# The last expert slot of each layer, computed by halves of the inner channels

## The chip, the cores and the metric

The kernel runs on one core of a Trainium2 chip. Its time is the device time of one execution in microseconds (us). Before the change it is 1138.62 us, the median of three runs (1137.08 to 1139.25). Five engines work side by side: TensorE (PE in the profile; its weight loads are shown apart as PEld), VectorE (DVE), ScalarE (ACT), GpSimd (POOL) and SyncE (SP), which issues most transfers. An engine takes its instructions in program order and waits on semaphores for the others. PSUM, into which PE writes, has eight banks of 512 float32 columns for each of 128 partitions.

## The reference, cut to what matters

Two layers work on 1024 tokens of 1024 channels. The first mixes tokens by a Fourier transform, the second by a gated convolution. After the mixer of each layer a router gives every token two of 16 experts, and the token's update is the weighted sum of what these two return:

```python
for e in range(N_EXPERTS):
    he = jax.nn.silu(h @ w_gate[e]) * (h @ w_up[e])
    y = y + comb[:, e:e + 1] * (he @ w_down[e])
x = x + g2 * y
```

`w_gate[e]` and `w_up[e]` are 1024 by 256, `w_down[e]` is 256 by 1024. The 256 columns of `he` are called the inner channels here.

## The kernel before, in words

**Slots.** The 2048 pairs of token and expert of a layer are sorted by expert and padded into slots of 128 rows, each with one expert. How many slots are used is only known at run time; the program ends a layer through a chain of branches, and whichever branch is taken runs `slot` for all but two slots, `closing` for the last but one, `last` for the last and `drain` after it. The two layers use 46 slots in all.

**One slot.** GpSimd gathers 128 rows of tokens (`gather`). PE transposes them (`transposes`), ACT and DVE split the result into a rounded part XTH and a rest XTL. The experts' weights are split in the same way into WH and WL, and WDH and WDL. `gate_up_chunks` makes gate and up in one bank, the gate in columns 0 to 255 and the up part in columns 256 to 511, from 8 chunks of 128 channels with three products each (XTH by WH, XTH by WL, XTL by WH): 24 matmuls of 512 columns. ACT takes the SiLU of the gate (`gate`, into SG), DVE multiplies by the up part (`gated`, into HE), PE transposes both halves of HE into bank 3 (`hidden_transposes`). The down projection (`down`) then adds two parts in banks 4 and 5: inner channels 128 to 255 as plain float32 (HETF by the second half of the raw weights), and inner channels 0 to 127 as three rounded products (HETH by WDH, HETH by WDL, HETL by WDH). DVE weights the rows (`y_evac`, 1024 columns in one instruction, into YO) and GpSimd scatters them to DRAM with an add (`scatter`).

**Order.** Nothing is scheduled: each engine's order is the order in which the code of that engine is written. In `slot` the down projection of an earlier slot stands between the stages of a later one, so PE has other work while ACT and DVE finish a stage. In `last` nothing later is left to stand there.

**What follows the last slot.** In the second layer the last scatter (`drain`, line 706) ends the program. It waits for its rows and for the scatter before it to have landed (`y_scattered`). In the first layer the last slot's rows don't go through DRAM: `last_rows` weights them into YL by halves, ACT rounds them (YLH), DVE makes the rest (YLL), and `last_sums` on PE puts them in token order with one-hot matmuls. The other slots' sums come back from DRAM: GpSimd raises `rest_scattered` (line 712) when the scatter of the last slot but one has landed, SP then loads eight tiles X of 128 tokens (line 608), and `summed` on DVE (line 1663) adds the two, tile by tile, waiting for the sums on PE and for the load of that tile. After the fifth tile come the norm of the first four tiles (`normed`), the transposes of the next mixer and its matmuls.

Of the kernel before, what the change touches and what calls it, by code (L numbers as in the profile page):

```python
# [23 lines left out]
P = 128  # L24
SEQ, D = 1024, 1024
NT = SEQ // P
NC = D // P
BANK = 512
# [99 lines left out]
def backbone(nc, x, c, w_ada, b_ada, norm_mix, norm_ffn, fourier_w_out, conv_w_in, conv_w, conv_w_out,  # L128
# [4 lines left out]
    ds = bass.ds  # L133
# [212 lines left out]
    last_scattered, rest_scattered = sem("last_scattered"), sem("rest_scattered")  # L346
    yl_ready, yl_high, yl_low, last_mm, x_summed = (sem(n) for n in ("yl_ready", "yl_high", "yl_low", "last_mm", "x_summed"))
    x_back = [sem(f"x_back{i}") for i in range(4, NT)]
# [412 lines left out]
    def _(act):  # L761
# [103 lines left out]
        for layer in range(2):  # L865
# [146 lines left out]
            def last(s):  # L1012
                hidden_high(s - 1)
                xt_high(s)
                down_high(s, down_loaded(s))
                gate(s)
                hidden_high(s)

# [36 lines left out]
            if layer == 0:  # L1055
# [8 lines left out]
                for h in range(2):  # L1064
                    half = slice(h * BANK, (h + 1) * BANK)
                    act.wait_ge(yl_ready, h + 1)
                    nc.scalar.activation(YLH[:, half], YL[:, half], ACT.Copy).then_inc(yl_high, 1)
                high(0, 0, 1, None)
# [91 lines left out]
    def _(dve):  # L1160
# [178 lines left out]
        for layer in range(2):  # L1339
# [255 lines left out]
            def last_rows(s):  # L1595
                dve.wait_ge(yd_mm, s + 1)
                for h in range(2):
                    half = slice(h * BANK, (h + 1) * BANK)
                    V.scalar_tensor_tensor(out=YL[:, half], in0=bank(4 + h), scalar=WOF[:, s:s + 1], in1=G2[:, half],
                                           op0=ALU.mult, op1=ALU.mult).then_inc(yl_ready, 1)  # L1600
                for h in range(2):
                    half = slice(h * BANK, (h + 1) * BANK)
                    dve.wait_ge(yl_ready, h + 1)
                    dve.wait_ge(yl_high, h + 1)
                    V.tensor_tensor(YLL[:, half], YL[:, half], YLH[:, half].bitcast(f32),
                                    ALU.subtract).then_inc(yl_low, 1)
# [25 lines left out]
            def last(s):  # L1632
                at = expert_of(s)
                het_split(s - 1)
                xt_low(s)
                y_evac(s - 1, 1 - s % 2)
                down_low(s, at)
                if layer == 0:
                    token_marks(s)
                gated(s, s % 2)  # L1640
                het_split(s)
                if layer:
                    y_evac(s, s % 2)
                else:
                    last_rows(s)
# [16 lines left out]
            def summed(m):  # L1662
                dve.wait_ge(last_mm, m + 1)
                dve.wait_ge(home_in(m), home_count(m, 1))
                V.tensor_tensor(X[:, m, :], X[:, m, :], bank(sum_bank(m), 2), ALU.add).then_inc(x_summed, 1)
# [149 lines left out]
    def _(pe):  # L1815
# [195 lines left out]
        for layer in range(2):  # L2011
# [176 lines left out]
            def last(s):  # L2188
# [4 lines left out]
                down_of(s - 1, before)  # L2193
                gate_up(s, s % 2)
                pe.wait_ge(he_ready, s + b0 + 1)
                hidden_transposes(s, s % 2)
                down_of(s, at)

            def last_sums(m):
                if m >= 4:  # L2200
                    pe.wait_ge(x_summed, (1, 2, 3, 7)[m - 4])
                for i, part in enumerate((YLH, YLL)):
                    for h in range(2):
                        if m == 0:
                            pe.wait_ge((yl_high, yl_low)[i], h + 1)
                        ins = T.matmul(bank(sum_bank(m) + h), ONEHOT[:, m, :], part[:, h * BANK:(h + 1) * BANK],
                                       start=i == 0, stop=i == 1)
                ins.then_inc(last_mm, 1)

# [133 lines left out]
```

## Time and profile before

| what | us |
|---|---|
| median of three runs | 1138.62 (1137.08 to 1139.25) |
| the profiled execution | 1137.65 |
| its span, from the first to the last instruction | 1135.9 |
| outside the span | 1.75 |
| PE busy | 1072.3 (94% of the span) |
| DVE busy | 803.0 (71%) |
| ACT busy | 476.0 (42%) |
| mean granted TensorE clock | 0.982 |

Read the table with the chain of waits beside it: busy time says which engine is full on average, and the chain says, stretch by stretch, which work the end of the program waited for. For the end of a layer the average says little; there the timeline of each engine is to be read.

### The profile page before, as it was taken

To read this page: it belongs to the slowest core of one execution; us is meant where nothing else is said; L and a number is where in the kernel's file an instruction comes from. 1 tells how busy PE (TensorE), PEld (TensorE's weight loads), DVE (VectorE), ACT (ScalarE), POOL (GpSimd) and SP (SyncE) were. 2 spreads that over 40 slices of the span, in tenths; PEclk is the share of its full clock that TensorE was granted. 3 is DMA by queue.
4 is the path that set the end of the run, shared out by engine and by line. 5 is a ranking of instruction groups with operands and counts; after the bars stand their busy time and mean duration, and the time that the engine had idled before them with its cause. 6 is when DMAs were issued, how large, how long until landed. Compare 5 with 4: busy or idle time off the path is not lost.

```text
span 1135.9 us, 14919 instructions
## 1 busy us (share of the span) xinstructions
PE 1072.3 (94%) x4735; PEld 791.5 (70%) x4735; DVE 803.0 (71%) x975; ACT 476.0 (42%) x673; POOL 169.4 (15%) x131
## 2 busy tenths in 40 slices
PE   4999999899999999689999999999999899999994
PEld 2554447577777777468888888878887577776772
DVE  5886997888888888666434434454574888997892
ACT  6211134366766664561111111142232466666651
POOL 2102021122223322200000000000000122222231
PEclk9989999999999999899999999999999999999998
DMA  9877749687988975713733223313133898998853
GB/s 363 322 281 295 279 169 408 244 269 207 292 293 272 357 228 133 250 38 112 277 130 111 93 75 127 129 40 146 74 130 137 332 325 265 341 343 264 257 121 47
DMA packets 81441, 243.65 MB, mean 215 GB/s; under 512 B 9440, under 2 KB 34232, under 8 KB 72124
## 3 DMA queue, kind: packets, MB, share of 16 engines
q1 hardware_dynamic: 62436, 188.88, 44.1%
q0 software_dynamic: 17344, 48.30, 16.6%
q10 hardware_dynamic: 1560, 5.26, 1.3%
q8 instruction: 46, 0.75, 0.3%
q14 instruction: 55, 0.45, 0.1%
HBM read 216.19 MB, written 40.89 MB: 226 GB/s over the span
## 4 chain that ended last, share of the span: by engine, by line
PE 79%; DVE 11%; DMA 4%; issue 3%; ACT 3%; POOL 0%; DVEq 0%; ACTq 0%; POOLq 0%
PE PS L2138 22%; PE PS L2007 8%; PE PS L2152 7%; PE PS L2293 7%; PE PS L2294 7%; PE PS L2297 7%; PE PS L2158 6%; PE PS L2119 4%; DVE ACC L1225 3%; PE PS L1859 3%; DMA WAE<-in_w_ada_dram 2%; PE PS L1821 2%; PE PS L2022 1%; ACT SQ L775 1%; DMA SLAB<-in_w_ada_dram 1%
## 5 line engine op out<-in xcount | busy, mean ns | idle before, releaser
L1481 DVE TENSOR_TENSOR WL<-RAW,WH 128x1024 fp32r<-128x1024 f32 x184 | 216.4, 1217 | 2.2 <-ACT WH L970 1.9
L970 ACT ACTIVATE WH<-RAW 128x1024 fp32r x176 | 176.4, 1053 | 32.9 <-issue 19.7
L2138 PE MATMUL PS<-WH,XTH 128*128 128x512 f32 x368 | 147.1, 400 | 3.3 <-issue 2.1
L2138 PE MATMUL PS<-WH,XTL 128*128 128x512 f32 x368 | 144.0, 391 | 0.0
L2293 PE MATMUL PS<-HTH,WINH 128*128 128x512 f32 x368 | 143.3, 389 | 0.3 <-DVE WINL L1659 0.3
L2138 PE MATMUL PS<-WL,XTH 128*128 128x512 f32 x368 | 143.5, 390 | 0.0
L2294 PE MATMUL PS<-HTL,WINH 128*128 128x512 f32 x368 | 143.2, 389 | 0.0
L2297 PE MATMUL PS<-HTH,WINL 128*128 128x512 f32 x368 | 113.3, 389 | 0.0
L2152 PE MATMUL PS<-WDR,HETF 128*128 x184 | 88.7, 605 | 4.6 <-issue 2.3
L1574 DVE SCALAR_TENSOR_TENSOR YO<-PS,WOF,ROWS 128x1024 f32<-128x1024 f32 x45 | 57.8, 1283 | 36.9 <-PE PS L2158 33.2
L2138 PEld LDWEIGHTS PS<-WH,XTH 128*128 128x128 f32 x368 | 69.2, 188 | 19.0 <-issue 3.1
L1225 DVE SCALAR_TENSOR_TENSOR ACC<-WA,SC,ACC 128x1024 f32<-128x1024 f32 (+1 forms) x56 | 71.8, 1282 | 12.3 <-DMA WA<-in_w_ada_dram 8.9
L2293 PEld LDWEIGHTS PS<-HTH,WINH 128*128 128x128 f32 x368 | 69.0, 188 | 15.1 <-DVE WINL L1659 0.7
L2138 PEld LDWEIGHTS PS<-WH,XTL 128*128 128x128 f32 x368 | 69.1, 188 | 14.7
L2294 PEld LDWEIGHTS PS<-HTL,WINH 128*128 128x128 f32 x368 | 69.1, 188 | 14.3
L2297 PEld LDWEIGHTS PS<-HTH,WINL 128*128 128x128 f32 x368 | 69.1, 188 | 14.3
L2138 PEld LDWEIGHTS PS<-WL,XTH 128*128 128x128 f32 x368 | 69.3, 188 | 13.2
L680 POOL DMA_INDIRECT XG<-h_dram,TOKI x46 | 51.6, 1121 | 157.6 <-PE PS L2119 100.8
L1062 ACT ACTIVATE WINH<-WINR 128x1024 fp32r<-128x1024 f32 x24 | 25.4, 1060 | 114.7 <-DMA WINR<-in_conv_w_in_dram 114.7
L1659 DVE TENSOR_TENSOR WINL<-WINR,WINH 128x1024 fp32r<-128x1024 f32 x24 | 29.3, 1222 | 53.9 <-ACT WINH L1062 53.8
L1559 DVE TENSOR_TENSOR XTL<-PS,XTH 128x1024 fp32r<-128x1024 f32 x44 | 53.8, 1224 | 18.9 <-ACT XTH L955 17.7
L670 POOL DMA_DIRECT2D out_dram<-X x8 | 4.4, 547 | 386.5 <-DVE X L1300 386.5
(264 smaller groups left out, 1811.2 us busy)
## 6 DMA issues: line engine op xcount, KB each, us to landing
RAW<-in_moe_w_gate_dram SPq DMA_DIRECT2D x32, 1024.0 KB, 8.3
RAW<-in_moe_w_up_dram SPq DMA_DIRECT2D x32, 1024.0 KB, 11.7
WDR<-in_moe_w_down_dram SPq DMA_DIRECT2D x32, 1024.0 KB, 10.2
WA<-in_w_ada_dram SPq DMA_DIRECT2D x28, 1024.0 KB, 7.7
WAE<-in_w_ada_dram SPq DMA_DIRECT2D x12, 1024.0 KB, 9.1
WINR<-in_conv_w_in_dram SPq DMA_DIRECT2D x24, 512.0 KB, 3.7
SLAB<-in_w_ada_dram SPq DMA_DIRECT2D x8, 1024.0 KB, 12.0
X<-x_dram SPq DMA_DIRECT2D x16, 512.0 KB, 5.7
```

Of the source, the lines that this page charges most:

```text
L970: nc.scalar.activation(piece_of(WH[par], i), raw_piece(at, i), ACT.Copy).then_inc(w_high, 1)
L1225: ins = V.scalar_tensor_tensor(out=dst, in0=WA_ALL[par][:, k, :], scalar=SC[:, at:at + 1], in1=dst, op0=ALU.mult, op1=ALU.add)
L1481: V.tensor_tensor(piece_of(WL[par], i), raw_piece(e, i), piece_of(WH[par], i).bitcast(f32), ALU.subtract).then_inc(w_low, 1)
L1559: V.tensor_tensor(XTL[:].rearrange("p c n -> p (c n)"), bank(0, 2), XTH[:].rearrange("p c n -> p (c n)").bitcast(f32), ALU.subtract).then_ ...
L1574: V.scalar_tensor_tensor(out=YO[par][:], in0=bank(4, 2), scalar=WOF[:, ds(s, 1)], in1=G2, op0=ALU.mult, op1=ALU.mult).then_inc(yo_ready, 1)
L2007: ins = T.matmul(bank(b + h), z[m % 2][:, ch, :], w[:, ch, h * BANK:(h + 1) * BANK], start=ch == 0 and i == 0, stop=ch == NC - 1 and i == 2)
L2138: ins = T.matmul(bank(2), x[:, ch, :], w[par][:, :, ch, :], start=ch == 0 and i == 0, stop=ch == NC - 1 and i == 2)
L2152: T.matmul(bank(4 + h), HETF[:], W[:, h * BANK:(h + 1) * BANK], start=True, stop=False)
L2158: ins = T.matmul(bank(4 + h), x[:], w[:, h * BANK:(h + 1) * BANK], start=False, stop=i == 2)
L2293: T.matmul(bank(b), WINH[par][:, ch, :], HTH[:, ch, cols], start=ch == 0, stop=False)
L2294: T.matmul(bank(b), WINH[par][:, ch, :], HTL[:, ch, cols], start=False, stop=False)
L2297: ins = T.matmul(bank(b), WINL[par][:, ch, :], HTH[:, ch, cols], start=False, stop=ch == NC - 1)
```

## The change

In `last`, and nowhere else, the work is cut by halves of the inner channels.

- PE makes gate and up for inner channels 128 to 255 first, into bank 6, and then those for 0 to 127, into bank 7: 48 matmuls of 256 columns in the place of 24 of 512.
- ACT and DVE make HE of channels 128 to 255 while PE is in the second half. PE transposes it three chunks ahead of the end of that half, and ACT evacuates it as HETF.
- After the second half PE runs the float32 part of the down projection for bank 4, then the transpose of the other half of HE, then the float32 part for bank 5, and then the three rounded products bank by bank.
- Each bank is signalled on its own (`part_mm`, `yd_mm`), and DVE weights the rows of bank 4 while PE is in bank 5. In the first layer `last_rows` had halves already, but waited for both banks ahead of the first.
- Semaphores: `part_mm` (PE), `part_dve` and `part_act` take the places of `last_mm`, `yl_ready` and `yl_high`, and count the new steps too.

The core of the difference (the semaphores' renaming and the layer's own counts are in the functions printed above):

```diff
@@ ACT, last
-                gate(s)
-                hidden_high(s)
+                act.wait_ge(part_mm, 11 * layer + 1)
+                act.wait_ge(he_ready, s + b)
+                nc.scalar.activation(SG[:, P:2 * P], bank(6)[:, 0:P], ACT.Silu).then_inc(part_act, 1)
+                act.wait_ge(part_mm, 11 * layer + 2)
+                nc.scalar.activation(HETF[:], bank(3)[:, P:2 * P], ACT.Copy).then_inc(het_full, 1)
+                act.wait_ge(gu_mm, s + (b + 1))
+                nc.scalar.activation(SG[:, 0:P], bank(7)[:, 0:P], ACT.Silu).then_inc(silu_g, 1)
+                act.wait_ge(he_tr, s + (b + 1))
+                nc.scalar.activation(HETH[:], bank(2)[:, 0:P], ACT.Copy).then_inc(het_high, 1)
...
@@ DVE, last_rows
-                dve.wait_ge(yd_mm, s + 1)
+                for h in range(2):
+                    if h == 0:
+                        dve.wait_ge(part_mm, 3)
+                    else:
+                        dve.wait_ge(yd_mm, s + 1)
+                    half = slice(h * BANK, (h + 1) * BANK)
+                    V.scalar_tensor_tensor(out=YL[:, half], in0=bank(4 + h), scalar=WOF[:, s:s + 1], in1=G2[:, half],
+                                           op0=ALU.mult, op1=ALU.mult).then_inc(part_dve, 1)
...
@@ DVE, last
+                he = HE[s % 2]
+                dve.wait_ge(part_act, 3 * layer + 1)
+                V.tensor_tensor(he[:, P:2 * P], SG[:, P:2 * P], bank(6)[:, P:2 * P], ALU.mult).then_inc(part_dve, 1)
                 if layer == 0:
                     token_marks(s)
-                gated(s, s % 2)
-                het_split(s)
+                dve.wait_ge(silu_g, s + (b + 1))
+                V.tensor_tensor(he[:, 0:P], SG[:, 0:P], bank(7)[:, P:2 * P], ALU.mult).then_inc(he_ready, 1)
+                dve.wait_ge(het_high, s + (b + 1))
+                V.tensor_tensor(HETL[:], bank(2)[:, 0:P], HETH[:].bitcast(f32), ALU.subtract).then_inc(het_low, 1)
                 if layer:
-                    y_evac(s, s % 2)
+                    dve.wait_ge(y_added, s + (b - 1))
+                    for h in range(2):
+                        half = slice(h * BANK, (h + 1) * BANK)
+                        if h == 0:
+                            dve.wait_ge(part_mm, 14)
+                        else:
+                            dve.wait_ge(yd_mm, s + (b + 1))
+                        ins = V.scalar_tensor_tensor(out=YO[s % 2][:, half], in0=bank(4 + h), scalar=WOF[:, ds(s, 1)],
+                                                     in1=G2[:, half], op0=ALU.mult, op1=ALU.mult)
+                    ins.then_inc(yo_ready, 1)
...
@@ PE, last
-                gate_up(s, s % 2)
...
+                def inner_half(f, chunks):
+                    for ch in chunks:
+                        if ch % 2 == 0:
+                            pe.wait_ge(w_low, s * PIECES + (b0 * PIECES + ch // 2 + 1))
+                        for i, (x, w) in enumerate(((XTH, WH), (XTH, WL), (XTL, WH))):
+                            ins = T.matmul(bank(7 - f)[:, 0:2 * P], x[:, ch, :], w[s % 2][:, :, ch, f * P:(f + 1) * P],
+                                           start=ch == 0 and i == 0, stop=ch == NC - 1 and i == 2)
+                    return ins
+
+                inner_half(1, range(NC)).then_inc(part_mm, 1)
+                inner_half(0, range(NC - 3))
+                pe.wait_ge(part_dve, 3 * layer + 1)
+                T.transpose(bank(3)[:, P:2 * P], HE[s % 2][:, P:2 * P], ident).then_inc(part_mm, 1)
+                inner_half(0, range(NC - 3, NC)).then_inc(gu_mm, 1)
...
+                T.matmul(bank(4), HETF[:], W[:, 0:BANK], start=True, stop=False)
                 pe.wait_ge(he_ready, s + b0 + 1)
-                hidden_transposes(s, s % 2)
-                down_of(s, at)
+                T.transpose(bank(2)[:, 0:P], HE[s % 2][:, 0:P], ident).then_inc(he_tr, 1)
+                T.matmul(bank(5), HETF[:], W[:, BANK:2 * BANK], start=True, stop=False)
...
+                for h in range(2):
+                    for i, (x, w) in enumerate(((HETH, WDH), (HETH, WDL), (HETL, WDH))):
+                        ins = T.matmul(bank(4 + h), x[:], w[:, h * BANK:(h + 1) * BANK], start=False, stop=i == 2)
+                    ins.then_inc((part_mm, yd_mm)[h], 1)
```

How PE's order moves at the end of the second layer's last slot, first before (WDR is the raw down weight, K the identity, HE the inner channels):

```order
L2138 MATMUL PS<-WH_103,XTL 128x512
L2145 MATMUL PS<-K,HE_117 128x128 [waits he_ready]
L2152 ISA [waits het_full,yo_ready]
L2152 MATMUL PS<-WDR_102,HETF 128x512
L2158 MATMUL PS<-WDH,HETH 128x512 [waits wd_low,het_low,het_high]
L2158 MATMUL PS<-WDL,HETH 128x512 x2
L2158 MATMUL PS<-WDH,HETL 128x512 x2
```

Both transposes, and all of the down projection, stand behind the wait for HE. The same place now:

```order
L2228 MATMUL PS<-WH_103,XTL 128x256
L2235 MATMUL PS<-K,HE_117 128x128 [waits part_dve]
...
L2240 ISA [waits het_full,yo_ready]
L2240 MATMUL PS<-WDR_102,HETF 128x512
L2242 MATMUL PS<-K,HE_117 128x128 [waits he_ready]
L2243 MATMUL PS<-WDR_102,HETF 128x512
L2249 MATMUL PS<-WDH,HETH 128x512 [waits wd_low,het_low,het_high]
L2249 MATMUL PS<-WDL,HETH 128x512
L2249 MATMUL PS<-WDH,HETL 128x512
```

One transpose has moved into the gate and up matmuls, and half of the float32 part stands ahead of the wait for the rest of HE; the three rounded products now end one bank before they begin the next. On DVE the same slot's end was this:

```order
L1548 TENSOR_TENSOR HE_117<-SG,PS 128x256 [waits silu_g]
L1540 TENSOR_TENSOR HETL<-PS,HETH 128x128 [waits het_high,het_full]
L1574 SCALAR_TENSOR_TENSOR YO_112<-PS,WOF,ROWS 128x1024 [waits y_added,yd_mm]
```

and is this now, where YO are the weighted rows:

```order
L1650 TENSOR_TENSOR HE_117<-SG,PS 128x128 [waits part_act]
L1654 TENSOR_TENSOR HE_117<-SG,PS 128x128 [waits silu_g]
L1656 TENSOR_TENSOR HETL<-PS,HETH 128x128 [waits het_high]
L1665 SCALAR_TENSOR_TENSOR YO_112<-PS,WOF,ROWS 128x512 [waits part_mm,y_added]
L1665 SCALAR_TENSOR_TENSOR YO_112<-PS,WOF,ROWS 128x512 [waits yd_mm]
```

The first product of HE no longer stands behind the whole gate, and the first half of the rows behind one bank only.

## Rows read from the trace of the kernel before

**Rows 1.** The page: the span, and the shares of the chain by engine.

```profile
span 1135.9 us, 14919 instructions
...
PE 79%; DVE 11%; DMA 4%; issue 3%; ACT 3%; POOL 0%; DVEq 0%; ACTq 0%; POOLq 0%
```

**Rows 2.** Chain of waits, second layer's end: start us, us, what.

```profile
1093.76 1.72 PE PS L2152 x4
...
1111.30 5.45 PE PS L2138 x24
...
1116.77 0.39 ACT SG L995
...
1117.19 0.43 DVE HE L1548
...
1118.14 0.29 ACT HETF L974
1118.43 0.25 issue
1118.68 1.98 PE PS L2152 x4
1120.65 1.41 PE PS L2158 x6
...
1122.09 1.29 DVE YO L1574
...
1124.32 1.54 POOL out_dram L691
```

**Rows 3.** Timeline there: start us, us, engine, line, operation [idle before <-releaser].

```profile
1111.13 0.39 PE L2138 MATMUL PS<-WH,XTH 128*128 128x512 f32 x1
...
1116.35 0.39 PE L2138 MATMUL PS<-WH,XTL 128*128 128x512 f32 x1
...
1117.67 0.44 PE L2145 MATMUL PS<-K,HE 128*128 128x128 f32 x2 [0.93 <-DVE HE L1548]
...
1118.69 0.29 DVE L1540 TENSOR_TENSOR HETL<-PS,HETH 128x128 fp32r<-128x128 f32 x1 [1.08 <-ACT HETH L975]
```

**Rows 4.** Scatters of the second layer: timeline, landing of that one, landing of seven.

```profile
1114.95 1.54 POOL L691 DMA_INDIRECT out_dram<-YO,TOKI  x1 [5.82 <-DMA out_dram<-YO,TOKI]
...
DMA to landing us min/median/max: 6.0/6.0/6.0
...
DMA to landing us min/median/max: 5.0/6.5/7.2
```

**Rows 5.** Timeline from the first layer's last slot on, PE and DVE.

```profile
449.30 0.39 PE L2138 MATMUL PS<-WH,XTH 128*128 128x512 f32 x1
451.99 1.28 DVE L1591 SCALAR_TENSOR_TENSOR ONEHOT<-K,TOKF 128x1024 fp32r<-128x1024 f32 x1
460.25 1.41 DVE L1599 SCALAR_TENSOR_TENSOR YL<-PS,WOF,ROWS 128x512 f32<-128x512 f32 x2 [3.11 <-PE PS L2158]
461.72 0.50 PE L2206 MATMUL PS<-YLH,ONEHOT 128*128 128x512 f32 x1 [1.51 <-ACT YLH L1067]
469.30 0.70 PE L2206 MATMUL PS<-YLH,ONEHOT 128*128 128x512 f32 x2 [1.29 <-issue]
470.50 1.22 DVE L1665 TENSOR_TENSOR X<-X,PS 128x1024 f32<-128x1024 f32 x1 [1.08 <-PE PS L2206]
```

**Rows 6.** Line 608, the fifth load of X alone: its issue and its landing.

```profile
L608 SPq DMA_DIRECT2D X<-x_dram x1: 1095/1095/1095, 461.0 to 461.0; - x1
...
DMA to landing us min/median/max: 8.5/8.5/8.5
```

**Rows 7.** Timeline, matmuls of few columns with a weight load each.

```profile
201.40 0.90 PE L2090 MATMUL PS<-BOTH,ONER 128*128 128x112 f32 x7
213.16 1.97 PE L2110 MATMUL PS<-SLOTW,ROWHOT 128*128 128x64 f32 x16
1105.52 1.05 PE L2119 MATMUL PS<-K,XG 128*128 128x128 f32 x8
```

**Rows 8.** One stretch: PE, PEld, DVE, ACT, POOL busy, granted clock, DMA share, GB/s.

```profile
478.00:480.00 2.00, 1.96 (x8) 1.49 (x8) 1.94 (x4) 2.00 (x4) 0.00 (x0) 0.50 0.89 170
```

More of the change, by code:

```diff
@@ L346, in backbone @@
     last_scattered, rest_scattered = sem("last_scattered"), sem("rest_scattered")
-    yl_ready, yl_high, yl_low, last_mm, x_summed = (sem(n) for n in ("yl_ready", "yl_high", "yl_low", "last_mm", "x_summed"))
+    part_dve, part_act, yl_low, part_mm, x_summed = (sem(n) for n in ("part_dve", "part_act", "yl_low", "part_mm", "x_summed"))
     x_back = [sem(f"x_back{i}") for i in range(4, NT)]
@@ L1065, in _ @@
                     half = slice(h * BANK, (h + 1) * BANK)
-                    act.wait_ge(yl_ready, h + 1)
-                    nc.scalar.activation(YLH[:, half], YL[:, half], ACT.Copy).then_inc(yl_high, 1)
+                    act.wait_ge(part_dve, h + 2)
+                    nc.scalar.activation(YLH[:, half], YL[:, half], ACT.Copy).then_inc(part_act, 1)
                 high(0, 0, 1, None)
@@ L1595, in last_rows @@
             def last_rows(s):
-                dve.wait_ge(yd_mm, s + 1)
+                for h in range(2):
[6 more added lines that the diff above has]
+                                           op0=ALU.mult, op1=ALU.mult).then_inc(part_dve, 1)
                 for h in range(2):
                     half = slice(h * BANK, (h + 1) * BANK)
[L1599 to L1604, printed above, removed]
+                    dve.wait_ge(part_dve, h + 2)
+                    dve.wait_ge(part_act, h + 2)
                     V.tensor_tensor(YLL[:, half], YL[:, half], YLH[:, half].bitcast(f32),
@@ L1662, in summed @@
             def summed(m):
-                dve.wait_ge(last_mm, m + 1)
+                dve.wait_ge(part_mm, m + 4)
                 dve.wait_ge(home_in(m), home_count(m, 1))
@@ L2193, in last @@
                 down_of(s - 1, before)
-                gate_up(s, s % 2)
-                pe.wait_ge(he_ready, s + b0 + 1)
-                hidden_transposes(s, s % 2)
-                down_of(s, at)
+                pe.wait_ge(xt_act, s + (b0 + layer + 2))
+                pe.wait_ge(xt_dve, s + (b0 + layer + 2))
+                if layer == 0:
+                    pe.wait_ge(cols_ready, 1)
+                def inner_half(f, chunks):
[11 more added lines that the diff above has]
+                inner_half(0, range(NC - 3, NC)).then_inc(gu_mm, 1)
+                pe.wait_ge(yo_ready, s + b0)
+                pe.wait_ge(het_full, s + (b0 + 1))
+                W = down_part(at, 1)
+                T.matmul(bank(4), HETF[:], W[:, 0:BANK], start=True, stop=False)
+                pe.wait_ge(he_ready, s + b0 + 1)
+                T.transpose(bank(2)[:, 0:P], HE[s % 2][:, 0:P], ident).then_inc(he_tr, 1)
+                T.matmul(bank(5), HETF[:], W[:, BANK:2 * BANK], start=True, stop=False)
+                pe.wait_ge(het_high, s + (b0 + 1))
+                pe.wait_ge(het_low, s + (b0 + 1))
+                pe.wait_ge(wd_low, s + (b0 + 1))
+                for h in range(2):
+                    for i, (x, w) in enumerate(((HETH, WDH), (HETH, WDL), (HETL, WDH))):
+                        ins = T.matmul(bank(4 + h), x[:], w[:, h * BANK:(h + 1) * BANK], start=False, stop=i == 2)
+                    ins.then_inc((part_mm, yd_mm)[h], 1)
             def last_sums(m):
```

4 lines of the change are left out of this document (2 added, 2 removed).

## The prediction

> **What bounds the kernel now.** I read the page first: PE ends 79% of the chain of waits [rows 1], so time is won where PE stands still or where something else ends the chain. The change touches only the last slot of each layer, so I then read the chain in order of time at the second layer's end [rows 2]. The reader is to see a ladder there: gate and up on PE, then SiLU (ACT), product (DVE), transposes (PE), HETF (ACT), float32 part and rounded products (PE), rows (DVE), scatter (GpSimd), each behind the one before. The timeline of the engines [rows 3] gives the clock times: PE is idle for 0.93 us ahead of the transposes, and from the end of gate and up to the end of the rows, 1122.09 + 1.29 = 1123.38, it is one engine at a time. Last come the two places where the time won has to go through: the scatter before the last [rows 4], and, in the first layer, the sums behind the last slot [rows 5] with the loads that they meet [rows 6].
>
> **The change part by part, second layer.** All times from the first gate matmul, 1111.13 [rows 3]. Before: SiLU at 5.64, product at 6.06, transposes at 6.54, float32 part at 7.55, rounded products done and rows begun at 10.96, rows done at 12.25 [rows 2, 3].
>
> *Gate and up.* 24 matmuls of 512 columns start 5.22/23 = 0.227 us apart [rows 3]. No row shows a 256-column matmul of this kind. From below: half, 0.114. From above: weight load and stream one after the other. A load with hardly any columns behind it bounds the load: 16 matmuls of 64 columns take 1.97, and without the tail of the last (about 0.28: the 0.39 of one with 512 columns, less half of 0.227) (1.97 - 0.28)/15 = 0.113; seven of 112 columns and fewer, and eight of 128, give the same to a few ns [rows 7]. So 0.113 + 0.114 = 0.227 each. I take 0.12: at 512 columns a load of 0.113 is plainly hidden, since its sum with the stream would not fit into 0.227, and at 256 both are equally long, so that the load still just fits beside the stream; the few ns are for what doesn't halve. So 48 x 0.12 + 0.11 (the transpose in between) = 5.87 in the place of 5.45: a price of 0.42, and the SiLU of the second half starts at 6.06.
>
> A rule of the Trainium skill speaks against that. By "TensorE: Matmul & The Clock Gate" (Part 3, The mechanism: what overlaps and what doesn't) a weight load runs beside a matmul in flight only where the two use different row groups; here all use all rows. By it the upper end, 0.227, would hold, and 48 of them would take 10.9. The 512-column rows disagree with it: at 0.227 with a load of 0.113 each there is no room for the two in a row.
>
> *First half, beside PE.* Its last matmul ends at 24 x 0.12 + 0.16 = 3.04. SiLU of 128 columns: I take 0.28 from HETF, the same shape [rows 2] (the 256-column one is 0.39); product of 128: 0.29 from HETL [rows 3]. With hand-overs of 0.03 to 0.05 HE's half is there at 3.73. PE asks for it after 39 matmuls, at 4.68: a cover of 0.95. If it is gone, nine gate matmuls stand behind the wait, and all that follows with them. HETF is ready at 5.3, before PE's matmuls end. In the first layer the 1.28 of ONEHOT [rows 5] stands on DVE behind this product, from 3.7 to 5.0, clear of the next at 6.4.
>
> *Second half.* SiLU 6.06 to 6.34, product to 6.67. PE has the first float32 pair meanwhile: four take 1.72 where PE is full [rows 2], so 0.86, from 5.87 to 6.73. Transpose at 6.73, read by ACT 0.30 later, HETH to 7.3, HETL to 7.63: the rounded products may start at 7.68. Beside this PE has the second pair; with the 0.25 of issue that the chain shows ahead of that part after a wait [rows 2] it runs from 7.0 to 7.86. So these 0.6 us of ACT and DVE are covered, and PE is late, not HETL.
>
> *End.* Three products of 0.227 for bank 4: event at 7.86 + 0.68 + 0.17 = 8.71; three more: 9.39. Rows by halves are 1.41/2 = 0.70 apart [rows 5]: 8.75 and 9.45, done at 10.2. Against 12.25 that is 2.05 earlier.
>
> *Through the scatter.* It also waits for the one before: issued at 1114.95, landed after 6.0 [rows 4], at 1120.95. The rows are now done at 1111.13 + 10.2 = 1121.33, so the rows still decide, by 0.4. The 0.94 to the scatter and all behind it are unchanged. Second layer: **-2.05**. If that landing takes the longest of the seven, 7.2 [rows 4], it ends at 1122.15 and 0.8 of the gain is lost.
>
> **First layer.** Up to bank 4's event the same: YL begins at 8.75 in the place of 460.25 - 449.30 = 10.95, 2.2 earlier, and the rounding, the rests and the first sum on PE (461.72) with it [rows 5]. But the sums meet the loads of X, which start when the scatter of the slot before has landed; the change doesn't touch that. The fifth tile is issued at 461.0 and lands 8.5 later, at 469.5 [rows 6]; DVE adds it at 470.50, waiting for PE [rows 5]. So what is late next is the load: 470.50 - 469.5 = 1.0. The norm of the first four tiles stands behind this addition on DVE, and PE's next transposes behind the norm, so the whole program moves by that. PE's own sums have time: 2.2 earlier even its break of 1.29 ahead of the fifth tile's sums [rows 5] lies ahead of the load's end. First layer: **-1.0**, between -0.3 (the load lands 0.7 later) and -2.2 (it lands 1.2 earlier).
>
> One thing I leave at nothing: the granted clock was 0.50, the 1.2 GHz level, from 478 to 480 [rows 8], while PE did the next transposes and sums. PE is idle ahead of that; the idle time gets longer, as the sums end earlier and their successors move less. At 1.2 GHz already, this can hardly cost, and could give back up to some 1 us (half of PE's 1.96 busy there).
>
> **Sum.** 2.05 + 1.0 = 3.05 from the profiled execution: 1137.65 - 3.05 = 1134.6. That execution is 0.97 below the median of the runs; from the median, 1138.62 - 3.05 = **1135.6**.
>
> **The rivals.**
> *Both layers pay in full.* The fifth load lands early enough, or the clock comes back after it: 2.05 + 2.2 = 4.25, 1134.4. For it: eight loads share the DMA engines, and one landing is a number of one execution. Against: the start of the loads hangs on a scatter that doesn't move.
> *The gain is half lost in waits on transfers.* The fifth load 0.5 later, the last scatter held by the one before (half of the 0.8), or 0.13 for a matmul (0.5 in the second layer): each takes 0.4 to 0.5, and two or three together leave about 1.7, 1136.9. For it: 0.4 of cover at the scatter, and landings spread by over 2 us [rows 4].
> *The weight loads are not hidden at 256 columns: slower.* Place: the 48 matmuls. At 0.227 they take 48 x 0.107 = 5.1 more than I count; the second layer then loses 5.1 - 2.05 = 3.1 and the first 5.1 - 2.2 = 2.9, as its sums come behind the loads: 1144.6. It decides from 2.05/48 = 0.043 above 0.12, that is from 0.163 a matmul on. For it: load and stream are equally long here, with nothing to spare. Against: loads are hidden at 512 columns, and at 128 columns and fewer eight, seven or sixteen matmuls keep the pace of the load alone [rows 7]. The rule of the Trainium skill told above would have this rival come true.
> *The change doesn't do what it says*, because PE waits in the middle for the first half of HE: that takes a chain of 3.7 grown by over 0.95, for which no row speaks; it is in the second rival.
>
> **How the numbers follow.** Forecast 0.50, first rival 0.14, second 0.27, third 0.09. The forecast's own range is 1134.9 to 1136.3. The range, 1133.6 to 1138.2, takes in the first two rivals with the unknown of the clock (down to 1133.6) and the case where the first layer gives 0.3 and the second hardly anything; the third is left out. A measurement of this kernel can tell 0.2%, 2.3 us, from no change: 1136.3 is the line. Forecast (nearly all) and first rival lie below it, 0.62; the second and the forecast's upper edge are no change, 0.30; the third is slower, 0.08.
>
> **What would show it.** In the profile after: 256-column matmuls 0.12 apart; the one transpose in their midst without idle time ahead of it; SiLU of the second half about 6.1 after the first gate matmul; the products of bank 4 done at 8.7 and the rows done at 10.2; the last scatter bound by DVE, not by a landing; in the first layer YL begun 2.2 earlier, but the fifth addition bound by a DMA and only 1.0 earlier against the start of the slot. Wrong it is if matmuls are 0.16 or more apart, if the last scatter's idle time ends with the landing of the one before, or if the fifth addition still waits for PE.

## The result, and the profile after

The changed kernel takes 1142.95 us (median of six runs, 1140.48 to 1143.92) against 1138.36 of the kernel before beside it (six runs): a ratio of 1.0048, interval 1.0032 to 1.0064. The forecast was 1135.6. It is 4.6 us slower where 3 us faster were expected, and outside the range. The execution profiled below is the fastest of the six (1140.48), and its span is 2.5 longer than that of the profile before, so the profiles show 2.5 of the 4.6.

The page of the changed kernel, span and shares of the chain (before: [rows 1]):

```profile
span 1138.4 us, 15019 instructions
...
PE 64%; DMA 13%; DVE 12%; issue 7%; ACT 3%; POOL 0%; POOLq 0%; SPq 0%; DVEq 0%; ACTq 0%
```

PE has lost share to DMA and to "issue", which is time in which an engine waited for nothing that the profile shows. To see where, I cut both spans at the transposes of XG, the first work of PE in each slot (us, rounded):

| | to the first slot | slots of layer 1, first to last | between | slots of layer 2 | from its last slot to the end |
|---|---|---|---|---|---|
| before | 217.9 | 225.8 | 452.6 | 209.2 | 30.3 |
| after | 218.0 | 232.5 | 452.2 | 206.1 | 29.6 |

The two parts that hold the new last slots (the third and the fifth) got 0.4 and 0.7 shorter. The loss is in slots that the change doesn't touch: 6.7 us in the first layer, against 3.1 won in the second. A slot there takes 9.7 us. In the changed kernel those from slots 16, 17 and 19 take 12.3, 12.0 and 11.4. PE's timeline there (start, us, operation, idle before):

```profile
372.54 0.94 PE L2143 MATMUL PS<-K,XG 128*128 128x128 f32 x7
375.08 0.27 PE L2143 MATMUL PS<-K,XG 128*128 128x128 f32 x1 [1.59 <-issue]
375.97 1.55 PE L2176 MATMUL PS<-WDR,HETF 128*128 x3 [0.62 <-issue]
...
396.82 1.16 PE L2143 MATMUL PS<-K,XG 128*128 128x128 f32 x8 [2.12 <-issue]
...
418.01 1.16 PE L2143 MATMUL PS<-K,XG 128*128 128x128 f32 x8 [1.56 <-issue]
```

PE stops between the seventh and the eighth of eight like transposes, and nothing that the profile shows ends the stop. The same place in the kernel before has none; but that kernel has such a stop of its own, in slot 14 of the second layer:

```profile
372.29 1.05 PE L2119 MATMUL PS<-K,XG 128*128 128x128 f32 x8
...
1033.79 2.07 PE L2152 MATMUL PS<-WDR,HETF 128*128 x2 [2.34 <-issue]
```

Up to its rows the last slot itself does what was forecast. The changed kernel's second layer (before: [rows 2 to 4]):

```profile
1114.44 0.28 PE L2228 MATMUL PS<-WH,XTH 128*128 128x256 f32 x1
1114.55 0.28 PE L2228 MATMUL PS<-WL,XTH 128*128 128x256 f32 x1
...
1119.11 0.27 PE L2235 MATMUL PS<-K,HE 128*128 128x128 f32 x1
...
1120.44 1.54 POOL L691 DMA_INDIRECT out_dram<-YO,TOKI  x1 [5.59 <-DMA out_dram<-YO,TOKI]
1120.49 0.28 ACT L1022 ACTIVATE SG<-PS 128x128 f32<-128x128 f32 x1 [0.79 <-PE PS L2228]
1123.25 1.41 DVE L1665 SCALAR_TENSOR_TENSOR YO<-PS,WOF,ROWS 128x512 f32<-128x512 f32 x2 [1.14 <-PE PS L2249]
1127.53 1.54 POOL L691 DMA_INDIRECT out_dram<-YO,TOKI  x1 [5.55 <-DMA out_dram<-YO,TOKI]
```

The matmuls of 256 columns are 0.12 apart, the transpose in their midst has no idle time ahead of it, the SiLU of the second half starts 6.05 after the first gate matmul, and the rows are done 10.22 after it (12.25 before). But the last scatter waits for the landing of the one before and not for the rows: they are ready at 1124.66 and it starts 2.9 later, where 0.94 was the distance before.

### The profile page after: what moved, and what is told of

The parts are those of the page before. It is cut to its first block, busy times and chain, and to the rows that moved or that the text cites. A ratio compares the mean times of both kernels' runs of the same rounds, so it can differ in the third digit from the quotient of the medians.

```text
span 1138.4 us, 15019 instructions
## 1 busy us (share of the span) xinstructions
PE 1073.6 (94%) x4783; PEld 794.1 (70%) x4783; DVE 803.3 (71%) x978; ACT 476.4 (42%) x675; POOL 174.9 (15%) x131
## 4 chain that ended last, share of the span: by engine, by line
PE 64%; DMA 13%; DVE 12%; issue 7%; ACT 3%; POOL 0%; POOLq 0%; SPq 0%; DVEq 0%; ACTq 0%
PE PS L2162 14%; DMA out_dram<-YO,TOKI 10%; PE PS L2031 8%; PE PS L2346 7%; PE PS L2347 7%; PE PS L2350 7%; PE PS L2176 4%; PE PS L2182 4%; DVE ACC L1232 3%; PE PS L1883 3%; PE PS L2143 2%; PE PS L1845 2%; DMA WAE<-in_w_ada_dram 2%; ACT SQ L775 1%; PE PS L2046 1%
## 5 line engine op out<-in xcount | busy, mean ns | idle before, releaser
L2162 PE MATMUL PS<-WH,XTH 128*128 128x512 f32 x352 | 140.8, 400 | 3.4 <-issue 2.1
L2162 PE MATMUL PS<-WH,XTL 128*128 128x512 f32 x352 | 137.8, 391 | 0.0
L2162 PE MATMUL PS<-WL,XTH 128*128 128x512 f32 x352 | 137.3, 390 | 0.0
L2176 PE MATMUL PS<-WDR,HETF 128*128 x176 | 83.2, 595 | 2.3 <-ACT HETF L974 1.2
L1232 DVE SCALAR_TENSOR_TENSOR ACC<-WA,SC,ACC 128x1024 f32<-128x1024 f32 (+1 forms) x56 | 71.8, 1282 | 12.3 <-DMA WA<-in_w_ada_dram 8.9
L2162 PEld LDWEIGHTS PS<-WH,XTH 128*128 128x128 f32 x352 | 66.1, 188 | 18.9 <-issue 3.2
L2162 PEld LDWEIGHTS PS<-WH,XTL 128*128 128x128 f32 x352 | 66.1, 188 | 14.0
L2162 PEld LDWEIGHTS PS<-WL,XTH 128*128 128x128 f32 x352 | 66.2, 188 | 12.5
```

The lines of the kernel that those rows point to most:

```text
L1232: ins = V.scalar_tensor_tensor(out=dst, in0=WA_ALL[par][:, k, :], scalar=SC[:, at:at + 1], in1=dst, op0=ALU.mult, op1=ALU.add)
L2162: ins = T.matmul(bank(2), x[:, ch, :], w[par][:, :, ch, :], start=ch == 0 and i == 0, stop=ch == NC - 1 and i == 2)
L2176: T.matmul(bank(4 + h), HETF[:], W[:, h * BANK:(h + 1) * BANK], start=True, stop=False)
```

## The experiments

Three theories at first. **A**: a step of the ending in PE's program is a branch; the body with the closing and the last slot stands right behind the test and is jumped over until its step comes. The change makes each of these bodies 49 instructions longer in the first layer (337 for 288, as built: 24 more matmuls with a weight load each, and a wait) and 48 in the second. PE waits for instructions because it jumps further. **B**: the new last slot or its collisions cost the time. **C**: any shift of the code's place does it. A fourth, D, came out of the first eight runs.

**Long code that is not executed, and short code that is not executed.** The first run puts 256-column matmuls into the bodies that this input jumps over, in the kernel before; the second puts the short last slot of before into them, in the changed kernel.

```
-                gate_up(s, s % 2)
+                if taken:
+                    gate_up(s, s % 2)
+                else:
...
+                            for i, (x, w) in enumerate(((XTH, WH), (XTH, WL), (XTL, WH))):
+                                ins = T.matmul(bank(7 - f)[:, 0:2 * P], x[:, ch, :], w[s % 2][:, :, ch, f * P:(f + 1) * P],
+                                               start=ch == 0 and i == 0, stop=ch == NC - 1 and i == 2)
...
-                    last(2 * i - 1)
+                    last(2 * i - 1, i == 12 - layer)
```

> The kernel before, with one thing of the change: in the branches of the ending that this input does not take, TensorE's last slot has the 48 matmuls of 256 columns instead of the 24 of 512. The branches that are taken stay as they were, so every instruction executed is that of before. Theory A (the longer bodies that TensorE jumps over at each step of the ending make it wait for its instructions): slower than before by 4 to 9 us, 1142.5 to 1147.5, with idle put down to issue ahead of the transposes of XG in slots 14 to 23. Theory B (the new last slot itself, its loads of X and its scatter cost the time): same as before, within 0.2%. Theory C (any shift of the code's place changes the waits, whichever way): anywhere, no sign expected.

Measured: 1149.41, ratio 1.0096 (1.0072 to 1.0119), 1.9 above A's range. Slots of the first layer 234.9, of the second 211.4. What PE waited for from 340 to 440 (line, releaser, us in total, times, longest):

```profile
PE PS L2119 <- issue: 4.0, 2, 2.2
PE PS L2152 <- issue: 2.8, 1, 2.8
```

Every executed instruction is that of before, so B can't be the whole of it.

```
-                    last(2 * i - 1)
+                    (last if i == 12 - layer else last_short)(2 * i - 1)
```

> The changed kernel, but in the branches that this input does not take TensorE's last slot is the short one of before; the two branches that are taken (one in each layer) are the changed ones. Theory A: the waits ahead of the last slot go back to those of before and the last slot's own gain shows: faster than before by 1.5 to 4 us, 1134.5 to 1137. Theory B: like the changed kernel, 1142 to 1144. Theory C: no sign expected.

Measured: 1134.35, ratio 0.9966 (0.9950 to 0.9982), just below A's range. This looks like the forecast's gain, but it isn't: its parts are 217.0, 225.7, 453.0, 207.7 and 30.1. The waits of the changed kernel are gone from the first layer. Against the kernel before, next to nothing is won behind the last slots in this profile: of its 2.5, 1.5 lie in the second layer's slots, where the kernel before has its own wait, and 0.9 ahead of the first slot, where the two run the same code.

**The place alone.** Increments of a semaphore that nobody waits for, at the start of PE's program:

```
+        for _ in range(48):
+            pe.sem_inc(win_free, 1)
```

> The kernel before, with 48 increments of a semaphore that nobody waits for at the start of TensorE's program: all of its later code stands 48 instructions further on, and no branch is longer. Theory A: same as before, within 0.2% (the 48 take under 2 us while TensorE has nothing to do). Theory C: differs from before by over 2 us, either way. Theory B says nothing of it: same.

Measured: 1133.96, ratio 0.9967 (0.9954 to 0.9979). Faster by 3.5 us with more instructions. A is refuted in its plain form. The slots take 225.5 in the first layer and 206.5 in the second, where the changed kernel has 206.1; so another place alone gives nearly all of the 3.1 that the changed kernel won there. The same on the changed kernel, and 128 on the kernel before:

> The changed kernel, with 48 increments of a semaphore that nobody waits for at the start of TensorE's program, so that all of its later code stands 48 instructions further on. So far: 48 on the kernel before took 3.5 us off; longer branches that are not taken put 11 us on. Theory A (the length of the branches decides, the place shifts it by a few us): the waits ahead of the last slots stay within 3 us of those of the changed kernel, 1139 to 1145, and slower than the kernel before with the same shift (1134.0) by at least 5 us. Theory C (only the place decides): the waits go or halve, 1133 to 1137. Theory B (the last slot itself): 1142 to 1144 whatever the place.

Measured: 1148.28, ratio 1.0095 (1.0063 to 1.0128), above what any of the three theories had. The slots of the first layer take 242.6:

```profile
PE PS L2145 <- issue: 9.9, 4, 3.1
```

> The kernel before, with 128 such increments at the start of TensorE's program. Theory A: its branches are as short as before, so the waits for instructions stay between those at shift 0 and at shift 48: 1133.5 to 1138.5. Theory C: anywhere from 1133 to 1150, as with the longer branches that are not taken.

Measured: 1153.46, ratio 1.0151 (1.0113 to 1.0190). Some 4 of it are the 128 increments: they last until 20.3, the first matmul starts 5.5 later than before and the first slot 4.2 later, at 222.1 (48 are over at 8.1, ahead of the first matmul at 14.7). The rest is waits: 236.0 and 211.4 in the slots. Short bodies can be as bad as long ones. A's expectation missed by 15 us.

**Other layouts of the changed kernel.** In two runs PE's common head of both sides of a step (transposes, down part, half of gate and up) stands once ahead of the branch; in the first of them the sums of chunks 0 to 3 also stand behind the branches. A third exchanges the sides, so that the slots are fallen into and the long body is reached by one jump.

```
+                head(2 * i - 2)
                 with pe.If(used < 2 * i + 1):
-                    closing(2 * i - 2)
+                    closing_tail(2 * i - 2)
```

> The changed kernel, with TensorE's branches made shorter: what both sides of each step of the ending begin with (transposes of XG, the down part of the slot two before, the hidden transposes and half of gate and up) stands once ahead of the branch, and the sums of the first layer's four first chunks behind the last branch instead of in each. The order of what is executed is the same. Theory A: the waits for instructions fall below those of the kernel before, 1133 to 1137. Theory B: like the changed kernel, 1142 to 1144. Theory C: no sign expected.

Measured: 1139.85, ratio 1.0026 (1.0008 to 1.0043). That is above A's range. The waits at the transposes are gone (227.3 in the first layer's slots, with one of 1.84 left in slot 18), but one of 5.55, put down to issue, stands ahead of the sums behind the branches (ahead of the first of them, not of the fifth as the next expectation has it), and slots 17 and 18 of the second layer take 3.1 longer.

> The changed kernel, with what both sides of each step of the ending begin with (the transposes of XG, the down part of the slot two before, the hidden transposes and the first half of gate and up) once ahead of the branch; the first layer's four first sums stay in the body, unlike in the run that moved them behind the branches and came to 1139.85 with a wait of 5.55 us ahead of the fifth. Theory A: that wait falls to about 3 and the branches are still shorter than those of the changed kernel: 1134.5 to 1140. Theory B: 1142 to 1144. Theory C: no sign expected.

Measured: 1135.49, ratio 0.9985 (0.9970 to 1.0000), in A's range.

> The changed kernel, with the two sides of each step of TensorE's ending exchanged: the two ordinary slots stand right behind the test and the long body with the last slot is reached by a jump, once, so that nothing is jumped over on the way there. What is executed, and in which order, is the same. Theory A: the three waits in slots 16 to 20 of the first layer go; one jump into the closing body is left, and one out of it, at up to 3 us each: 1132 to 1138, and the last slot of the first layer begins by 1.5 to 6.8 us earlier. Theory B: 1142 to 1144. Theory C: no sign expected.

Measured: 1139.89, ratio 1.0015 (0.9990 to 1.0039), above A's range. The first layer's slots before the jump run at 9.7 without a stop, as expected, and the one jump into the body waits:

```profile
432.23 0.67 PE L2143 MATMUL PS<-K,XG 128*128 128x128 f32 x2 [1.86 <-issue]
```

This run also shows the undisturbed supply. From 240 to 420 PE's program runs straight on, without a jump; the row of the DMA queues for that stretch (packets, MB, share):

```profile
q8 instruction: 7, 0.11, 0.3%
```

That is a packet of 16 KB every 25.7 us. Two slots, 193 instructions in the program as built, take 19.4; so a packet is 256 instructions. (The trace has 1785 instructions of PE and its weight loads there, 255 for each of the seven packets; so I take this queue for PE's own.)

**Theory D.** PE has the piece of 256 instructions in which it is and the next one. A jump that lands in the next piece costs nothing, one that lands past it waits for a piece that has yet to come, and one that lands shortly ahead of the next piece's end runs out a few instructions later. One number had to be read off, where the pieces begin: the stop after seven transposes (14 instructions) puts an end of a piece some 16 instructions behind that jump's target. The rest follows from the built program. Where each jump of the first layer lands, counted from the start of the piece in which it stands (512 is the end of the next), and in brackets what the slot ahead of it and the slot behind it took together beyond 19.4 us:

| | slot 14 | slot 16 | slot 18 | slot 20 |
|---|---|---|---|---|
| before | 429 (0.0) | 398 (0.0) | 367 (0.4) | 336 (0.0) |
| before, 48 further | 477 (0.0) | 446 (0.0) | 415 (0.0) | 384 (0.0) |
| before, 128 further | 301 (1.2) | 526 (4.7) | 495 (4.5) | 464 (-0.1) |
| before, long code not taken | 477 (0.1) | 494 (3.0) | 511 (2.1) | 528 (4.2) |
| after | 478 (0.2) | 496 (2.6) | 514 (2.4) | 532 (1.9) |
| after, 48 further | 526 (3.8) | 544 (4.7) | 562 (3.8) | 580 (5.1) |

All twelve landings from 494 on wait. The Trainium skill has this rule ("Runtime: NRT & Kernel Launch", Instruction fetch mechanics): instructions come in blocks of 16 KiB, and a taken branch whose target lies outside the current window of two pages stalls for a fetch. The trace agrees: the eight landings past 512 all stop; the four from 494 to 511, still inside such a window, stop too.

Of the twelve landings up to 478 one waits by over 0.4: 301, whose jump stands only 12 instructions behind the start of its piece, so that the next one may still be on its way. (In the run with the heads and sums moved a jump 38 behind a start, to 271, takes 2.1.) The kernel before's wait in the second layer fits too: 495. One stop doesn't fit. In the run with the long code not taken, the jump at slot 16 of the second layer lands at 352, and PE stands still there:

```profile
1063.78 1.43 PE L2119 MATMUL PS<-K,XG 128*128 128x128 f32 x8 [2.46 <-issue]
```

That jump stands 47 behind the start of its piece, as far as the kernel before's jump to 336, which costs nothing. So how far behind a start a jump is safe isn't shown. Two runs test D ahead of the result, with code that is never executed and the bodies as long as in the changed kernel:

```
             used = slots_used(pe)
+            if (192, 60)[layer]:
+                with pe.If(used < PAIRS // P + 1):
+                    for _ in range((192, 60)[layer]):
+                        pe.sem_inc(win_free, 1)
```

> The changed kernel, with 192 instructions that are never executed put into TensorE's program ahead of slot 1 of the first layer and 60 ahead of slot 1 of the second (a branch on a slot count that this input does not have). The bodies are as long as in the changed kernel; only their place differs. New theory D, from the eight runs so far: TensorE's instructions come in pieces of 16 KB, which is 256 of them; it holds the piece it is in and the next one; a jump over a body of 338 waits where it lands past the end of the next piece, or shortly ahead of that end. Counted from a piece's start (the place that the waits of the kernel before and of the changed one agree on), the four jumps of the first layer land at 478, 496, 514 and 532 in the changed kernel, and at 415, 433, 451 and 469 here, the three of the second at 421, 406 and 391, as good as before. D: no wait over 0.5 us in slots 14 to 21 of the first layer, which takes 225 to 226.5 us from its first to its last slot (232.6 in the changed kernel), 1132.5 to 1136.5 in all. Theory A (length alone): 1140 to 1145. Theory B (the last slot itself): 1142 to 1144.

Measured: 1132.86, ratio 0.9961 (0.9946 to 0.9975). The first layer's slots take 225.7, and PE's waits from 340 to 460 name no issue:

```profile
PE PS L2259 <- ACT YLH L1074: 1.6, 1, 1.6
PE PS L2176 <- ACT HETF L974: 0.6, 1, 0.6
PE PS L2169 <- DVE HE L1555: 0.3, 1, 0.3
```

> The changed kernel, with 112 instructions that are never executed ahead of slot 1 of the first layer. D: the jumps of the first layer land at 591 (past the end of the next piece) and then at 353, 371 and 389, those of the second at 536, 521 and 506: one wait of 2 to 5 us at slot 14 of the first layer and none at slots 16, 18 and 20, where the changed kernel has its three; and in the second layer, which has next to none in the changed kernel, waits at slots 14, 16 and 18, 5 to 12 us together; 1139 to 1148 in all. Theory A: the three waits stay in slots 16 to 20 of the first layer and none comes in the second, 1140 to 1145. Theory B: 1142 to 1144 with no statement on the place.

Measured: 1143.10, ratio 1.0048 (1.0024 to 1.0073). The waits moved to where D put them, first layer slot 14 and second layer slots 14, 16 and 18, and are gone from slots 16 to 20 of the first:

```profile
353.33 0.49 PE L2143 MATMUL PS<-K,XG 128*128 128x128 f32 x2 [1.99 <-issue]
...
1036.11 0.60 PE L2143 MATMUL PS<-K,XG 128*128 128x128 f32 x3 [1.76 <-issue]
...
1058.22 0.49 PE L2143 MATMUL PS<-K,XG 128*128 128x128 f32 x2 [2.38 <-issue]
...
1081.49 0.49 PE L2143 MATMUL PS<-K,XG 128*128 128x128 f32 x3 [1.73 <-issue]
```

A had the waits stay where they were, B says nothing of the place. D foretold both runs.

**Can the layout be better still?** Two runs on the kernel with the common heads, one with a better place in the second layer, one with the sums of chunks 4 to 6 ahead of the jump out of the body.

> The changed kernel with the common heads ahead of the branches (1135.49 us), and 45 instructions that are never executed ahead of slot 1 of the second layer. Jumps of 265 and 232 instructions land at 477, 422, 367 and 312 in the first layer as in that run, and at 468, 380 and 292 in the second, where the third of that run stood 14 behind the start of a piece, and its next piece came late. D: the second layer loses 1 to 2.5 us less, 1133 to 1135. Theory A: 1135.5, unchanged. Theory B says nothing.

Measured: 1135.01, ratio 0.9983 (0.9966 to 1.0001). The slots of the second layer fell from 209.2 to 207.4 as expected; the ratio hardly moved (0.9985 to 0.9983).

> The changed kernel with the common heads ahead of the branches, the sums of chunks 4 to 6 of the first layer inside the body ahead of the jump out of it, and 200 instructions that are never executed ahead of slot 1 of the first layer. D: the jumps land at 447, 417, 387 and 357 in the first layer and at 286, 454 and 366 in the second, so there is no wait in the slots; the jump out of the body now waits behind the last sums and not ahead of the fifth, where the changed kernel's TensorE stands still for 3.10 us with the fifth addition to X: 0 to 2.5 us off, 1131.5 to 1135. Theory A: 1135 to 1136. Theory B says nothing.

Measured: 1133.73, ratio 0.9965 (0.9951 to 0.9980). No wait in the first layer's slots (225.2; one of 0.79 in the second's slot 14), but the part between the layers takes 454.9 against 451.1 of the run before it: the loads of X start 16.7 after the last slot's start, against 14.5 in the run with 192 and 60. So moving the sums isn't shown to win anything.

**What the new last slot is worth.** Both kernels without waits at the first jumps, twice on one chip each.

```
+            if (0, 200)[layer]:
+                with pe.If(used < PAIRS // P + 1):
+                    for _ in range((0, 200)[layer]):
+                        pe.sem_inc(win_free, 1)
```

> The kernel before, with 200 instructions that are never executed ahead of slot 1 of the second layer, so that its three jumps there land at 440, 377 and 314 in the place of 495, 432 and 369 (the first of these waits 2.34 us); the first layer's stay at 429, 398, 367 and 336. D: the wait of 2.34 us, and with it the slot of 13.9 us, goes: 3 to 4.5 us off, 1133 to 1135. Theory A: unchanged. Read against the next run it gives the change's own worth with no waits for instructions in either kernel. D and the forecast's working (2.05 in the second layer, 1.0 in the first): 2 to 3 us between the two. If the last slot is worth nothing (B in its weak form): under 0.7 us.

Measured: 1135.42, ratio 0.9997 (0.9982 to 1.0012).

> The same kernel as the run of the changed one with 192 and 60 instructions that are never executed, once more beside the kernel before placed alike: 1131.5 to 1134, and 2 to 3 us below that.

Measured: 1134.99, ratio 0.9986 (0.9970 to 1.0002).

> The kernel before with the 200 instructions that are never executed ahead of slot 1 of the second layer, a second time, for the difference to the next run: so far 1135.42 here against 1134.99 there. If the last slot's gain is lost in about three of eleven executions to the chain of scatters at the end of the second layer (as in three profiles of eleven) and the first layer's is under 0.5 us, the two differ by 1 to 2.3 us; if the gain is lost in most executions, by under 0.7.

Measured: 1137.37, ratio 1.0012 (0.9993 to 1.0031).

> The changed kernel with the 192 and 60 instructions that are never executed, a third time: 1 to 2.3 us below the run before it in the first case, under 0.7 us in the second.

Measured: 1134.34, ratio 0.9980 (0.9966 to 0.9993).

The medians differ by 0.4 and 3.0, one below and one above what I expected (2 to 3, then 1 to 2.3). Over the 24 runs of each the changed kernel's mean is 2.2 lower, by the spread of the runs with an uncertainty of 1.4 (95%). So the last slot is worth something, about 1 to 3.5 us; one pair alone wouldn't have shown it.

My expectation of before_place missed: its wait of 2.34 is gone (slot 14 takes 9.7), yet the time didn't fall by 3 to 4.5. DVE's waits at that place, in the run (1035 to 1048) and then in the kernel before (1035 to 1052), show what came late next:

```profile
DVE YO L1574 <- POOLq L690: 3.3, 1, 3.3
```

```profile
DVE YO L1574 <- PE PS L2158: 5.6, 2, 4.7
```

With PE on time, DVE stands 3.3 us at its rows, behind a scatter on GpSimd's queue; the product behind them is late, and slot 15 takes 11.4. The second layer's slots fell by 1.6 and 2.3 and not by 4.2. Why the whole time fell by less than that, 0.9 in one comparison and not at all in the other, is open.

## Why the prediction was wrong

**The step that failed** is the first one: "The change touches only the last slot of each layer, so I then read the chain in order of time at the second layer's end". The change also makes every branch body that PE jumps over longer, and so moves each later jump within the pieces in which instructions arrive. Three jumps that had landed at 398, 367 and 336 land at 496, 514 and 532. That is 6.7 us in the first layer, more than the whole forecast gain; that a jump of the second layer left its bad place in the same move, worth 3.1, is luck. The page had a trace of it: 3% of the chain was issue [rows 1], and 2.34 us of it stood in a slot of the second layer, which I did not look into. The rule of the Trainium skill on taken branches, told above, bears on this step, and I weighed another one. The rival that ended slower, at 1144.6, came within 2 us of the result by luck: its mechanism didn't occur.

**Second layer, -2.05.** Right where the scatters let it through. From the last slot to the end six profiles with the last slot of before take 30.0 to 30.3. Of twelve with the new one eight take 27.8 to 28.1, 2.1 less; four take 29.6 to 31.3, the changed kernel's own among them. Its chain there:

```profile
1089.81 4.93 DMA out_dram<-YO,TOKI
1094.73 4.30 issue
1099.89 4.65 DMA out_dram<-YO,TOKI
1105.40 7.00 DMA out_dram<-YO,TOKI
1113.31 6.23 DMA out_dram<-YO,TOKI
1120.44 6.20 DMA out_dram<-YO,TOKI
1127.53 1.54 POOL out_dram L691
```

Four scatters in a row wait for each other's landing. They were late from 1089.81 on and never caught up; the scatter of that time lands 9.1 later. In the run with 192 and 60 the chain goes over the rows:

```profile
1115.43 1.42 DVE YO L1665 x2
1117.79 1.54 POOL out_dram L691
```

So the loss at the last scatter, which the second rival had at 0.4 and the bound at 0.8, and which my sum left out, came in four of twelve profiles and took 1.6 to 3.3. By my marks that, too, was a sign of a wrong step: the last scatter's idle time ends with the landing of the one before. The cover of 0.4 that I had counted [rows 4] was that of one landing, and the delay is one of the whole chain of scatters; the landing just ahead of the seven that I had read took 11.0. The chain is late with and without waits for instructions. The traces narrow down why. In the four late profiles the scatter sixth from the end, here that of 1089.81, lands after 8.8 to 9.3, and the load of the raw down weights (line 526) is issued 0.2 to 0.8 behind it. In the other eight that scatter lands after 6.0 to 7.1, and that load is not issued before 1.7 behind it. No run moves that load, so it isn't shown that the load holds up the scatter.

**First layer, -1.0.** Not borne out in size: between the layers the ten kernels with the new slot and their sums unmoved take 451.1 to 455.4, and six with the old slot 452.5 to 454.1. By the means that is 0.4. The rounded rows came as forecast: the first gate matmul starts at 456.07, YL at 464.82, 8.75 later. But in this profile the fifth addition is not bound by its own load, which is issued at 466.7 and lands 8.1 later, at 474.8 [rows 6]. The changed kernel's chain:

```profile
465.75 6.31 DMA X<-x_dram
...
472.15 1.22 DVE X L1689
473.37 0.04 issue
473.42 1.23 DVE X L1689
474.65 0.10 issue
474.75 2.06 PE PS L2259 x4
...
476.83 1.22 DVE X L1689
```

The third load holds the additions before the fifth, PE's next sums wait for those, and the fifth addition waits for PE [rows 5]. So of the 2.2 by which YL was earlier 0.4 arrives at the fifth addition (20.76 after the first gate matmul, 21.20 before). Over the same ten kernels it comes 19.85 to 22.24 after it, over the six 21.20 to 21.62, which is 0.8 earlier by the means; so the 1.0 may be nearly right at that addition, and by the means half of it is seen at the end of that stretch. I had followed the load of the tile that I watched and not those ahead of it. By my own marks this was a sign of a wrong step: the fifth addition still waits for PE.

**The weight loads.** Hidden at 256 columns: 0.12 apart, with a load of 0.113 each. (The seven matmuls of 112 columns [rows 7] give 0.103 by the same sum, 10 ns less and not a few; nothing hangs on it.) The measurement decides here: the third rival, and the rule of the Trainium skill that I had weighed, fall with the rows at 1114.44 and 1114.55.

**A better version.** The changed kernel with 192 and 60 instructions that are never executed was below the kernel before in all three comparisons (0.9961, 0.9986, 0.9980; the second interval reaches 1.0002), and so below the unplaced one, which stands at 1.0048. It is placed for these slot counts; another input takes other jumps.

## What to carry to other kernels

Before a change to unrolled code with branches is priced, count the instructions that each taken jump passes and where it lands, for the code that is not executed too; a few lines may move all the later jumps. A gain or loss of some us after an edit should be held against the same kernel with a few idle instructions ahead: if that moves as much, the edit's own worth is not yet measured. And where a chain of transfers runs beside the one that ends last, its slack counts over its whole length, not at its last link.

## What the runs showed of the hardware

Stops of PE with no releaser, "issue" in the profile, of 1.6 to 3.1 us each in the first layer at a jump that lands past the next piece of instructions or shortly ahead of its end, and up to 5.1 us for the two slots with what follows. Part of what follows is TensorE's clock: behind the kernel before's stop of 2.34 the granted clock, 1.00 until then, is 0.50 (the 1.2 GHz level) from 1033.8 to 1036.0 and back at 1.00 from 1038 on, and the slot takes 4.2 longer. Behind the stops of 1.59 to 2.12 in the changed kernel's first layer it stays at 1.00. Moved by 48 instructions that do nothing the kernel before went to 0.9967 of its time, and the changed one from 1.0048 to 1.0095. At the program's start 128 such instructions last until 20.3 and 48 until 8.1.
